# Two transformer blocks in split precision: the stationary weight tiles get three products of 256 columns into one accumulator

### What is the reference?

```python
# first block
z = rms_norm(x, mix_norm_g) @ w_in            # then mLSTM heads and forgetting attention
x = x + concat([ha, hb]) @ w_out
a, g = split(rms_norm(x, ffn_norm_g) @ w_up)  # 2048 -> 2 * 5632
x = x + (gelu(causal_dwconv(a)) * g) @ w_down # 5632 -> 2048
x = x + sigmoid(rms_norm(x, ple_norm_g) @ w_ple_gate) * (p @ w_ple_proj)
# second block
mod = silu(c) @ w_mod + b_mod                 # a vector, 2048 -> 6 * 2048
y = hybrid_mixer(rmsnorm(x) * (1 + sc_m) + sh_m, w_in, ...)   # gated convolution and linear attention
x = x + g_m * rmsnorm(y, ...)
u = causal_dwconv3(h @ w_up); g, val = split(u)
x = x + g_f * rmsnorm((silu(g) * val) @ w_down, ...)
```

### What was edited?

The product of 512 columns with `w_hi` becomes two products of 256 columns with the same tile of `w_hi`, the first with the high and the second with the low part of the activations. Both accumulate into columns 0 to 255 of the bank, as the product with `w_lo` did already. Columns 256 to 511 are no longer written, `copy_half` reads columns 0 to 255, and nothing is left to join: up1 and up2 do nothing in place of the addition, and `to_listed` loses its addition or has a copy in its place.

```diff
-                nc.scalar.activation(half[:, :, :], PS[:, st:st + NB, T:2 * T], ACT.Copy).then_inc(half_made, 1)
+                nc.scalar.activation(half[:, :, :], PS[:, st:st + NB, 0:T], ACT.Copy).then_inc(half_made, 1)
...
                     elif rstd is None:
-                        V.tensor_tensor(mix[:, blk:blk + NB, :], ps[:, :, 0:T], half[:, :, :], ALU.add).then_inc(evac_done, 1)
+                        V.tensor_copy(mix[:, blk:blk + NB, :], half[:, :, :]).then_inc(evac_done, 1)
                     else:
-                        steps.do(V.tensor_tensor(half[:, :, :], ps[:, :, 0:T], half[:, :, :], ALU.add))
                         V.tensor_tensor(mix[:, blk:blk + NB, :], half[:, :, :], every_block(rstd), ALU.mult)\
                             .then_inc(evac_done, 1)
...
-            def join_halves(layer, i, s, ps):
-                steps.do(V.tensor_tensor(half[:, :, :], ps[:, :, 0:T], half[:, :, :], ALU.add))
+            def half_kept(layer, i, s, ps):
+                return
...
-            stream("up1", join_halves, 5, up1_piece, opening=up1_opening)
+            stream("up1", half_kept, 3, up1_piece, opening=up1_opening)
...
-            stream("up2", join_halves, 9, up2_piece, opening=up2_opening)
+            stream("up2", half_kept, 7, up2_piece, opening=up2_opening)
...
                                 def all_hi():
                                     for b in range(NB):
-                                        ins = M(PS[:, bank + b, :], w_hi[:, slot, k, b * P:(b + 1) * P], x(c), start=begin, stop=end)
+                                        for lo in range(2):
+                                            ins = M(PS[:, bank + b, 0:T], w_hi[:, slot, k, b * P:(b + 1) * P],
+                                                    x(c)[:, lo * T:(lo + 1) * T], start=begin and not lo, stop=end and lo == 1)
                                     return ins
```

### What did one profiled run look like?

How to read it: one execution, slowest core, us unless ns; L and a number is a source line. 1 busy time by engine, 2 the same in 40 slices (tenths; PEclk the granted TensorE clock), 3 DMA queues, 4 the chain that set the end, 5 groups by cost and what they waited for, 6 DMA issues and landing times.

```text
span 2539.2 us, 36913 instructions
## 1 busy us (share of the span) xinstructions
PE 2497.0 (98%) x13287; PEld 2143.5 (84%) x13287; DVE 1808.8 (71%) x2428; ACT 1168.3 (46%) x1302; POOL 242.9 (10%) x430
## 2 busy tenths in 40 slices
PE   8999999999999999999999999999999999999998
PEld 6888887888888888888878888888888888888887
DVE  4677568688888888666677666777677777775454
ACT  4444445454444444444455444454644444444443
POOL 1111001112121121111114000001000000000000
PEclk8999999999999999999999999999999999999999
DMA  7667555778888888777776565567466666666654
GB/s 215 211 212 214 160 163 195 272 241 278 275 275 278 268 282 272 263 255 252 243 265 209 146 179 160 171 208 264 134 189 187 186 187 184 190 189 190 191 184 157
DMA packets 261431, 545.55 MB, mean 215 GB/s; under 512 B 20097, under 2 KB 21121, under 8 KB 261329
## 3 DMA queue, kind: packets, MB, share of 16 engines
q1 hardware_dynamic: 229985, 442.91, 56.4%
q0 software_dynamic: 31040, 100.98, 11.7%
q10 hardware_dynamic: 304, 0.27, 0.0%
HBM read 541.98 MB, written 2.10 MB: 214 GB/s over the span
## 4 chain that ended last, share of the span: by engine, by line
PE 93%; DVE 4%; ACT 1%; DMA 1%; issue 1%; POOL 0%; SPq 0%; DVEq 0%; POOLq 0%; ACTq 0%
PE PS L1768 37%; PE PS L1773 19%; PE PS L1747 11%; PE PS L1749 11%; PE PS L1748 11%; DVE w_lo L1037 1%; PE PS L1789 1%; DMA mod_w<-in_w_mod 1%; PE PS L2085 1%; DMA w_raw<-in_w_in 1%; ACT w_hi L583 0%; PE PS L1806 0%; DVE mod_acc L1024 0%; PE PS L1828 0%; PE PS L1950 0%
## 5 line engine op out<-in xcount | busy, mean ns | idle before, releaser
L1037 DVE TENSOR_TENSOR w_lo<-w_raw,w_hi 128x1024 fp32r<-128x1024 f32 x832 | 1016.7, 1224 | 566.4 <-ACT w_hi L583 553.4
L583 ACT ACTIVATE w_hi<-w_raw 128x1024 fp32r<-128x1024 f32 x832 | 880.0, 1059 | 1144.8 <-PE PS L1773 657.9
L1768 PE MATMUL PS<-xs,w_hi 128*128 128x512 f32 x4096 | 1117.5, 396 | 11.0 <-DVE w_lo L1199 6.8
L1768 PEld LDWEIGHTS PS<-xs,w_hi 128*128 128x128 f32 x4096 | 707.1, 190 | 114.7 <-issue 9.7
L1773 PEld LDWEIGHTS PS<-xs,w_lo 128*128 128x128 f32 x4096 | 620.9, 189 | 82.0
L1773 PE MATMUL PS<-xs,w_lo 128*128 128x256 f32 x4096 | 642.5, 281 | 0.0
L533 POOL DMA_DIRECT2D mod_w<-in_w_mod x384 | 207.6, 541 | 1493.8 <-DVE mod_acc L1022 873.0
L1024 DVE SCALAR_TENSOR_TENSOR mod_acc<-mod_w,c_act,mod_acc 128x512 f32<-128x512 f32 x360 | 269.1, 747 | 8.8 <-DMA mod_w<-in_w_mod 2.5
L1747 PE MATMUL PS<-w_hi,hs 128*128 128x512 f32 x704 | 274.9, 391 | 0.0
L1749 PE MATMUL PS<-w_hi,hs 128*128 128x512 f32 x704 | 274.0, 389 | 0.0
L1748 PE MATMUL PS<-w_lo,hs 128*128 128x512 f32 x704 | 273.9, 389 | 0.0
(11 more groups left out here) (324 smaller groups left out, 1445.0 us busy)
## 6 DMA issues: line engine op xcount, KB each, us to landing
w_raw<-in_w_up SPq DMA_DIRECT2D x352, 512.0 KB, 4.5
w_raw<-in_w_in SPq DMA_DIRECT2D x208, 512.0 KB, 3.7
mod_w<-in_w_mod POOLq DMA_DIRECT2D x384, 256.0 KB, 4.5
w_raw<-in_w_down SPq DMA_DIRECT2D x176, 512.0 KB, 4.3
w_raw<-in_w_out SPq DMA_DIRECT2D x64, 512.0 KB, 4.6
w_raw<-in_w_ple_gate SPq DMA_DIRECT2D x32, 512.0 KB, 4.6
xr<-in_x SPq DMA_DIRECT2D x4, 512.0 KB, 5.8
w_raw<-in_w_ple_proj SPq DMA_DIRECT2D x4, 512.0 KB, 6.2
```

Source lines behind the costliest of these rows:

```text
L583: nc.scalar.activation(w_hi[:, slot, :, :], w_raw[:, slot, :, :], ACT.Copy).then_inc(hi_made, 1)
L1037: V.tensor_tensor(w_lo[:, slot, :, :], w_raw[:, slot, :, :], w_hi[:, slot, :, :].bitcast(F32), ALU.subtract).then_inc(lo_made, 1)
L1768: ins = M(PS[:, bank + b, :], w_hi[:, slot, k, b * P:(b + 1) * P], x(c), start=begin, stop=end)
```

### How long did it take before?

| | |
|---|---|
| median of 3 runs | 2539.52 us (2539.28 to 2543.39) |
| the profiled execution | 2540.8 us, span 2539.2 us |
| granted clock of TensorE over the span | 0.99 of full speed |
| TensorE matmuls | 98% of the span |
| TensorE weight loads (beside the matmuls) | 84% |
| VectorE | 71% |
| ScalarE | 46% |

### What happened to the run time?

Run time went up by 1.3%.

The changed kernel takes 2572.77 us (median of 4 runs, 2570.83 to 2577.63), before 2540.01 us over the runs taken beside it (2539.28 to 2543.39). The ratio is 1.0130, with a 95% interval from 1.0114 to 1.0146: 29 to 37 us slower. The profiled execution took 2570.83 us, its span 2569.2 us against 2539.2 us.

What follows compares the result with a forecast made beforehand. The prediction took TensorE's gapless stream in 64 strips to bound the kernel. Its terms, +32 us for the strips, -1 us near the start and zero elsewhere, made +31 us, a 2570.5 us median; range 2541 to 2590 us.

Steps and rivals of the forecast that it cites:

- the run of eight: Trace row at a strip's last step in up2: eight 256-column products in a row, 120 ns each, taken as upper bound.
- What bounds: In the 64 strips TensorE's gapless stream sets the time: 22.44 us a strip in up2, 22.88 in up1.
- The pitch of 119.5 ns: Expected time between starts of 256-column products in the changed strips, between bounds of 113 and 120 ns.
- The pull downwards from `gate_block`: Two 256-column products into one bank there take 115 ns each, which drew the pitch a little below 120 ns.
- +32 us for the strips: TensorE's 192 products a strip at 119.5 ns: 22.94 us, +0.50 us a strip, +32 us for 64.
- -1 us for the rest: Taken off for in1a's strips near the start, where TensorE waits for data in any case: 1 us.
- Loads hidden at no extra price: The 4096 additional weight loads on TensorE cost nothing beyond the 120 ns pitch; the skill page's rule gave +437 us.
- VectorE and ScalarE at nothing: VectorE's 54 to 78 us less work and ScalarE's unchanged copy count zero, lying beside TensorE's gapless strips.
- Rival 1: In the strips, the pitch of short runs holds, 117.4 to 118.5 ns: +10 to +12 us, 2552 us; chance 0.17.
- rival 3: Strip products into one bank with one stationary tile run at 113 ns: faster, 2520 or 2492 us; chance 0.09.
- Rival 2: No change in the strips, gain and cost cancelling: pitch 116.5 to 117.4 ns, 2536 to 2545 us; chance 0.07.
- Rival 4: Instruction stream: the longer loop body must be fetched at 18 loop returns, up to +106 us on top; chance 0.05.

Runs made afterwards that it cites:

- no_join: Changed kernel with the `w_hi` product again one of 512 columns, high times low left out of the result, no additions: 2536.8 us, ratio 0.9991.
- split_keep: Kernel before with the `w_hi` product split into two of 256 columns, still into both bank halves, copy and addition kept: 2574.4 us, ratio 1.0143.
- runs16: Kernel before with only the order of products changed, to 16 of 512 columns and 16 of 256 in turn: 2529.14 us, ratio 0.9954.
- lo_outer: Changed kernel with four tiles' high parts first, then their low parts, so no neighbours share bank or weights: 2571.84 us, ratio 1.0130.
- before_again: Kernel before, unchanged, profiled a second time: span 2537.7 us.
- after_again: Changed kernel, unchanged, profiled a second time: span 2568.3 us.
- narrow_moving: Changed kernel with the product of high weights and low activations over 128 of 256 tokens, full weight load: 2531.06 us, one run.
- uneven: Kernel before with the 512 columns split into products of 384 and 128, halves joined as before: 2759.55 us, one run.

### Why was the prediction right?

The forecast was 2570.5 us, slower; the median is 2572.8 us. The pitch was the right unknown, and the run of eight the right row for it; that the total came within 2 us is partly luck. The steps, one by one:

- **What bounds.** TensorE's stream sets the time of the 64 strips. Confirmed in both directions: no_join takes away VectorE's additions and leaves the strips at 22.44 us, split_keep keeps them and has the loss. Two readings on the way were loose. The second window of the earlier trace rows is the one of up1, and its 22.00 us are a little less than a strip there (22.88). And the "two longest waits" of 9.4 and 6.8 us are sums over three and two waits, of which the longest are 5.0 and 5.9 us. Neither changes the sum.
- **The pitch of 119.5 ns.** It is 120 ns everywhere, the upper of the two bounds and the number of the run of eight. The products nearest to the new ones in length, load and neighbours were the right row to read. The pull downwards from `gate_block` was wrong: there the short products stand between long ones, and in runs16 too the first short one after a long one takes 113 ns, though its bank is another. One bank has no part in it (lo_outer, split_keep).
- **+32 us for the strips.** The term is 38.4 us, mis-sized by the half nanosecond: 192 x 64 x 0.5 ns = 6 us.
- **-1 us for the rest.** It is -8 us in the profiles and -6 us by the medians (32.8 less 38.4). The first strips of in1 alone gave back 3 us, and the openings of out1, in2 and up2 the others, for which the sum had nothing; up to 5.5 us of it can be the clock of TensorE (before_again and after_again). This error and the one before nearly cancel: that is the luck.
- **Loads hidden at no extra price.** The sum is right, since the pitch was read from a row that had the loads in it. What that pitch is made of was left open, but for a guess that a load is a little longer than its columns' stream. narrow_moving and line 1790 show that a product with a full load takes 112 to 115 ns with fewer columns, and 256 columns take 113 ns by the earlier trace rows. So the load is about as long as the columns, and not longer, and the two together take 120 ns. The bullet of the Trainium skill that the prediction weighed (page "TensorE: Matmul & The Clock Gate", section "The mechanism") is contradicted again: 4096 more loads cost 38 us in the strips, not 437. The same section also lets a load go ahead into the background weight buffer, which the prediction did not name; the overlap fits that, but no run shows which buffer a load uses.
- **VectorE and ScalarE at nothing.** Right in the loops; at most 3 us over all, and no_join's clock may account for those.
- **Rival 1** (117.4 to 118.5 ns) and **rival 3** (113 ns in one bank) fell with the 120 ns of the changed kernel's chain; lo_outer and split_keep add that bank and tile play no part. **Rival 2** fell with the result. **Rival 4** did not occur: in up2 the seams are 23.04 us apart across every return of the loop.

### What carries over to other kernels?

Cutting a product of 512 columns in two leaves the number of columns the same but asks for one more load of a tile. In this kernel a product with its own full load took 112 to 120 ns of the stream however few its columns were. Two halves of 256 columns cost 9 ns a tile more (0.60 us for the 64 of a strip); 384 and 128 already cost 57 ns. If products of two lengths must alternate, let them run in long turns: the order alone gave 0.46%. Removing an addition on VectorE that lies beside a gapless TensorE brought nothing in the strips; read a strip's window before paying TensorE time to remove it.

### What was not expected?

- 512 columns in a run cost 232, 230 and 228 ns on average in runs of 4, 8 and 16. By the starts of single products in runs16, the first five after a short one have 228 to 236 ns, the others 227 ns. What the first ones wait for is not settled.
- 256 columns with their load cost 120 ns, while half of 227 is 113 ns and a load with one column takes 112 ns. With half of every third load gone it is 117.7 ns on average (22.60 us for 192). No run here tells why the two side by side take longer than either.
- TensorE's clock falls at places that depend on the kernel, and this hides or feigns a few microseconds: no_join's profile is 8.2 us shorter than that of before with the same strips.
- A matmul's recorded start may lie only 0.06 us after the start of its own load, as at 2104.08 and 2104.14 in uneven, so the starts of single products of unequal length are no pitch; the period of the pattern is.
